# Starting the next front's norms and q, k, v projections between the last routing units, with each PSUM fill emptied in its own piece

### Which function is being tuned?

```python
h = rms_norm(x, attn_norm_w[l])
proj = h @ w_in[l]              # d_q, d_k, d_v, g_q+g_k, g_v, g_out (512 columns each), g_lr (16)
...                             # attention and GLA, each normalised per head
x = x + mix @ w_out[l]
h = rms_norm(x, ffn_norm_w[l])
# peer(h), in blocks of 128 tokens:
q = (xb @ w_q).reshape(tb, PEER_HEADS, 2, PEER_D_KEY // 2)
s = jnp.einsum('thcd,hckd->thck', q, sub_keys)
top_s, top_i = lax.top_k(s, kk)                      # kk = 16 of 128 keys in each of two books
cand = top_s[:, :, 0, :, None] + top_s[:, :, 1, None, :]
best_s, best_pos = lax.top_k(cand.reshape(tb, PEER_HEADS, kk * kk), kk)
gate = jax.nn.softmax(best_s, axis=-1)
act = jax.nn.gelu(jnp.einsum('td,thkd->thk', xb, u_tab[expert]), approximate=False)
x = x + jnp.einsum('thk,thkd->td', (gate * act), v_tab[expert])
```

### Which lines change?

The pieces of all fronts are put into one list, PARTS. From the piece of a front's last score or the start of its routing unit 5, whichever is later, the rest of it is merged with the next front's pieces below number 17: its two norms, the transposes of the normed tiles and the q, k, v products, six groups of two halves. The normed tile is written to the room of q and k (`dqk`), not of `mix`, since `mix` still holds scores; the norm waits for the front before to have its last score emptied, and ScalarE waits for the last routing unit only ahead of sources above 2. ScalarE empties every fill in the piece that fills it. In the opening front tile 0's steps move to lower pieces, its first routing unit from piece 20 to 18, the pieces emitted ahead of the slots from 25 to 23, and tile 1's products to other pieces. The due points are given anew.

```diff
-FRONT_ENDS = (112, 345, 601, 857)
-FIRST_UNITS = (None, 220, 476, 732)
+FRONT_ENDS = (125, 365, 621, 864)
+FIRST_UNITS = (None, 218, 474, 730)
 LEAD_ENDS = (-1, 14)
-LEAD_LOADS = (24, 60)
+LEAD_LOADS = (26, 62)
...
-            sources=PROJ_ORDER,
+            sources=(0, 1, 2, 3, 5, 4),
...
-        products |= {p: whole("in", j, 1) for j, p in enumerate((11, 13, 16, 21, 23, 25))}
-        products |= {14: whole("out", 0, 0), 15: whole("out", 1, 0), 18: whole("query", 0, 0),
-                     20: whole("query", 1, 0), 27: whole("query", 2, 0),
+        products |= {p: whole("in", j, 1) for j, p in enumerate((11, 15, 22, 24, 25, 26))}
+        products |= {12: whole("out", 0, 0), 13: whole("out", 1, 0), 16: whole("query", 0, 0),
+                     18: whole("query", 1, 0), 27: whole("query", 2, 0),
...
-        units = units_from(order, (20, 26, 33, 60, 65, 70, 76, 81))
+        units = units_from(order, (18, 25, 33, 60, 65, 70, 76, 81))
...
-            lr=((4, 0, 1), (16, 1, 2)),
-            qk=((6, 6, 6, 6, 7), (18, 18, 18, 18, 22)),
-            attn=((8, 8, 8, 8, 9, 9, 10, 11, 11), (9, 9, 9, 9, 10, 10, 11, 12, 12),
+            lr=((4, 0, 1), (11, 1, 2)),
+            qk=((6, 6, 6, 6, 7), (23, 23, 23, 23, 24)),
+            attn=((8, 8, 8, 8, 8, 8, 9, 9, 9), (9, 9, 9, 9, 9, 9, 10, 10, 10),
...
-            gla=((5, 5, 6, 6, 7, 8, 8, 9, 10, 10, 10, 10, 11, 11),
-                 (18, 18, 22, 25, 25, 26, 26, 27, 28, 28, 29, 30, 30, 31)),
-            sil=(10, 27),
-            finish=((12, 12, 12, 12, 12), steps(40, *range(5))),
-            mix=(13, 45),
-            adds={15: (0, 0), 16: (1, 0), 47: (0, 1), 49: (1, 1)},
-            stats=((16, 16, 17), (50, 51, 52)),
+            gla=((5, 5, 6, 6, 7, 7, 8, 8, 8, 9, 9, 9, 9, 9),
+                 (16, 16, 18, 23, 23, 23, 25, 27, 27, 28, 29, 30, 30, 31)),
+            sil=(9, 27),
+            finish=((10, 10, 10, 10, 10), steps(40, *range(5))),
+            mix=(11, 45),
+            adds={13: (0, 0), 14: (1, 0), 47: (0, 1), 49: (1, 1)},
+            stats=((14, 14, 15), (50, 51, 52)),
...
-            units=units, order=order, lam=(6, 7), alone=25, loads=loads, length=86, split=True)
+            units=units, order=order, lam=(6, 7), alone=23, loads=loads, length=86, split=True)
...
+    def merged(late, soon):
+
+        out, taken = [], 0
+        for n, group in enumerate(late, 1):
+            out.append(group)
+            while taken < len(soon) * n // len(late):
+                out.append(soon[taken])
+                taken += 1
+        return out
+
+    EARLY_PART, LATE_UNIT = 17, 5
+    sequence, ahead = [], 0
+    for k in range(FRONTS):
+        groups = groups_of(k)[ahead:]
+        if k + 1 == FRONTS:
+            sequence += groups
+            break
+        late_at = max(max(plans[k].scores), min(p for p, (n, _) in plans[k].units.items() if n == LATE_UNIT))
+        before = [group for group in groups if group[0][1] < late_at]
+        ahead = early(k + 1)
+        sequence += before + merged(groups[len(before):], groups_of(k + 1)[:ahead])
+    PARTS = [part for group in sequence for part in group]
...
-        h1 = mix
         work = sb("work", [P, 5 * D])
         dqk = work[:, 0:2 * D].rearrange("p (i c) -> p i c", i=HALF)
+        h1 = dqk
...
-            parts = (None for k in range(FRONTS) for _ in front(k))
+            fronts = [front(k) for k in range(FRONTS)]
+            parts = (next(fronts[k], None) for k, _, _ in PARTS)
...
-                    for kind, j, i, half in plan.products.get(p - 1, []):
+                    for kind, j, i, half in plan.products.get(p, []):
                         if kind == "in" and half == 1:
-                            if k and (j, i) == (0, 0):
+                            source = plan.sources[j]
+                            if k and source > 2:
                                 act.wait_ge(routed, k * QJ * HALF)
...
-                    for j, i in plan.scores.get(p - 1, []):
+                    for j, i in plan.scores.get(p, []):
...
-                        if p == plan.norm[i] + 3:
+                        if p == plan.norm[i] + 2:
                             empty_hT(k, i, "hT")
...
                             if i == 0:
                                 dve.wait_ge(attn_w_loaded, 16 * (l + 1))
+                                if k:
+                                    dve.wait_ge(act_filled, max(emptied(k - 1, "score", *unit)
+                                                                for unit in plans[k - 1].order))
```

More of the change, by code:

```diff
@@ L13 @@
 from contextlib import ExitStack
-from dataclasses import dataclass, field
+from dataclasses import dataclass
 import concourse.bass as bass
@@ L71 @@
     split: bool
-    act_order: list = field(default_factory=list)
-    dve_order: list = field(default_factory=list)
 class Count:
@@ L173, in steady @@
             qk=(steps(e, 8, 9, 10, 14, 15), steps(e, 10, 11, 12, 15, 16)),
-            attn=tuple(steps(e + 18 + 5 * s, 0, 1, 1, 2, 3, 4, 5, 7, 8) for s in range(ATTN_STEPS)),
+            attn=tuple(steps(e + 18 + 5 * s, 0, 1, 1, 2, 3, 4, 5, 7, 7) for s in range(ATTN_STEPS)),
             gla=tuple(steps(e + at, *range(14)) for at in (13, 27)),
@@ L210, in opening @@
-            sil=(10, 27),
-            finish=((12, 12, 12, 12, 12), steps(40, *range(5))),
-            mix=(13, 45),
-            adds={15: (0, 0), 16: (1, 0), 47: (0, 1), 49: (1, 1)},
-            stats=((16, 16, 17), (50, 51, 52)),
-            scores={19: [(0, 0)], 21: [(1, 0)], 30: [(2, 0)], 58: [(3, 0), (3, 1)], 61: [(0, 1)],
+            gla=((5, 5, 6, 6, 7, 7, 8, 8, 8, 9, 9, 9, 9, 9),
+                 (16, 16, 18, 23, 23, 23, 25, 27, 27, 28, 29, 30, 30, 31)),
+            sil=(9, 27),
@@ L216, in opening @@
+            finish=((10, 10, 10, 10, 10), steps(40, *range(5))),
+            mix=(11, 45),
+            adds={13: (0, 0), 14: (1, 0), 47: (0, 1), 49: (1, 1)},
+            stats=((14, 14, 15), (50, 51, 52)),
+            scores={17: [(0, 0)], 19: [(1, 0)], 30: [(2, 0)], 58: [(3, 0), (3, 1)], 61: [(0, 1)],
                     74: [(1, 1)], 75: [(2, 1)]},
-            units=units, order=order, lam=(6, 7), alone=25, loads=loads, length=86, split=True)
+            units=units, order=order, lam=(6, 7), alone=23, loads=loads, length=86, split=True)
@@ L219, in trunk @@
     plans = [opening()] + [steady() for _ in range(FRONTS - 1)]
[L221 to L246, removed]
-        return act, dve
@@ L249, in trunk, with groups_of @@
[L249 to L252, removed]
+    def groups_of(k):
+        groups = []
+        for p in range(plans[k].length):
+            products = plans[k].products.get(p, [])
+            for at in range(0, len(products), 2):
+                groups.append([(k, p, product) for product in products[at:at + 2]])
+            groups.append([(k, p, None)])
+        return groups
@@ new lines, in early @@
+    def early(k):
+        groups = groups_of(k)
+        return sum(group[0][1] < EARLY_PART for group in groups)
+    def merged(late, soon):
[17 more added lines that the diff above has]
+        sequence += before + merged(groups[len(before):], groups_of(k + 1)[:ahead])
@@ new lines, in trunk, with fills @@
+    PARTS = [part for group in sequence for part in group]
+    def fills(k, p):
+        act, dve, plan = [], [], plans[k]
+        act += [("lr", n) for n, (at, _, _) in enumerate(plan.lr) if at == p]
+        act += [("qkT", i, g) for i in range(HALF) if plan.qk[i][4] == p for g in range(2)]
+        for s, at in enumerate(plan.attn):
+            dve += [("qk", s, h, m) for h in range(2) if at[h] == p for m in range(2)]
+            act += [("aT", s, h) for h in range(2) if at[6] == p]
+            dve += [("pv", s)] * (at[7] == p)
+        for i, at in enumerate(plan.gla):
+            dve += [("gate", i)] * (at[0] == p)
+            act += [("gla", i, n) for n in range(2) if at[4] == p]
+            act += [("gla", i, 2)] * (at[7] == p)
+            dve += [("gq", i, s) for s in range(2) if at[9] == p]
+            dve += [("gu", i, 0)] * (at[10] == p)
+            dve += [("gu", i, 1), ("go", i)] * (at[12] == p)
+        act += [("score", j, i) for j, i in plan.scores.get(p, [])]
+        for i in range(HALF):
+            act += [("hT", i, g) for g in range(2) if plan.norm[i] + 2 == p]
+            act += [("mixT", i, g) for g in range(2) if plan.mix[i] == p]
+            act += [("h2T", i, g) for g in range(2) if plan.stats[i][2] == p]
+        return act, dve
@@ new lines, in trunk @@
+    act_fills, dve_fills = [], []
+    for k, p, product in PARTS:
+        if product is None:
+            act, dve = fills(k, p)
+            act_fills += [(k, *label) for label in act]
+            dve_fills += [(k, *label) for label in dve]
+        else:
+            kind, j, i, half = product
+            if half % 2:
+                label = (k, "wide", j, half // 2) if kind == "wide" else (k, kind, j, i)
```

(62 more changed lines are left out.)

### Where does the old version spend its time?

One profiled execution on the slowest core, in us unless ns is written; L12 is line 12 of the kernel. 1 busy time (PEld: TensorE's weight loads), 2 busy tenths in 40 slices (PEclk: granted clock), 3 DMA queues, 4 the chain that ended last, 5 costly groups with the idle time before them and its releaser, 6 DMA issues.

```text
span 3180.5 us, 34707 instructions
## 1 busy us (share of the span) xinstructions
PE 1984.1 (62%) x12208; PEld 895.9 (28%) x12208; DVE 2200.5 (69%) x5187; ACT 478.1 (15%) x791; POOL 1958.1 (62%) x2074
## 2 busy tenths in 40 slices
PE   7855654787865644886775554688775564444445
PEld 3532431333442311333352221233343231110111
DVE  2378488658567889557657878757856889855553
ACT  3221100223210001123210000122320001000000
POOL 0045666554656767656766677655665777777775
PEclk9977765897976655887886655698877665555555
DMA  8398999998999999999999999999999999999998
GB/s 312 132 357 317 404 407 405 341 350 322 378 405 407 396 408 409 382 379 391 386 405 390 397 408 409 383 405 372 352 406 387 409 405 409 409 409 410 409 408 332
DMA packets 362979, 1208.66 MB, mean 380 GB/s; under 512 B 38418, under 2 KB 38452, under 8 KB 362548
## 3 DMA queue, kind: packets, MB, share of 16 engines
q0 software_dynamic: 294912, 1073.87, 86.4%
q1 hardware_dynamic: 67892, 132.56, 11.3%
HBM read 1204.20 MB, written 2.10 MB: 379 GB/s over the span
## 4 chain that ended last, share of the span: by engine, by line
DMA 30%; PE 24%; DVE 17%; POOL 14%; issue 13%; ACT 3%; SPq 1%; DVEq 0%; POOLq 0%; ACTq 0%
DMA u_ring<-in_peer_u,experts 20%; DMA v_ring<-in_peer_v,v_index 9%; PE act_bank L1254 8%; POOL v_ring L644 7%; POOL u_ring L644 7%; PE peer_acc L1471 4%; DVE u_ring L1208 4%; PE dve_banks L1254 3%; PE act_bank L1296 2%; PE act_bank L1238 1%; PE act_bank L1339 1%; PE peer_acc L1254 1%; DVE work L942 1%; DVE xs L1154 1%; DVE work L931 1%
## 5 line engine op out<-in xcount | busy, mean ns | idle before, releaser
L1208 DVE SCALAR_TENSOR_TENSOR u_ring<-u_ring,h_bank 128x1024 f32<-128x1024 f32 x1024 | 1250.1, 1221 | 654.5 <-DMA u_ring<-in_peer_u,experts 627.7
L1471 PE MATMUL peer_acc<-v_ring,v_wts 128*32 128x256 f32 x8192 | 894.7, 536 | 862.8 <-DMA v_ring<-in_peer_v,v_index 829.2
L644 POOL DMA_INDIRECT v_ring<-in_peer_v,v_index x1024 | 978.0, 955 | 615.8 <-PE peer_acc L1471 362.4
L644 POOL DMA_INDIRECT u_ring<-in_peer_u,experts x1024 | 974.6, 952 | 590.4 <-issue 243.6
L1471 PEld LDWEIGHTS peer_acc<-v_ring,v_wts 128*32 128x32 f32 x8192 | 210.6, 130 | 1450.2 <-DMA v_ring<-in_peer_v,v_index 1151.4
L1254 PE MATMUL act_bank<-w_ring,hT 128*128 128x512 f32 x608 | 296.4, 633 | 8.9 <-ACT h L690 5.5
L1296 PE MATMUL act_bank<-hT,w_ring 128*128 128x256 f32 x640 | 174.7, 433 | 4.1 <-ACT work L690 4.1
L1254 PEld LDWEIGHTS act_bank<-w_ring,hT 128*128 128x128 f32 x608 | 116.2, 201 | 158.1 <-issue 158.1
L849 ACT ACTIVATE acts<-dots 128x16 f32<-128x16 f32 x64 | 13.8, 216 | 942.1 <-DVE u_ring L1208 942.0
L1296 PEld LDWEIGHTS act_bank<-hT,w_ring 128*128 128x128 f32 x640 | 136.9, 220 | 47.0 <-issue 23.8
L690 ACT ACTIVATE work<-act_bank 128x512 f32<-128x512 f32 x66 | 39.2, 594 | 585.2 <-PE act_bank L1254 287.5
(11 more groups left out here) (203 smaller groups left out, 1886.5 us busy)
## 6 DMA issues: line engine op xcount, KB each, us to landing
w_ring<-in_w_in SPq DMA_DIRECT2D x25, 2048.0 KB, 18.1
w_ring<-in_peer_w_q SPq DMA_DIRECT2D x18, 2048.0 KB, 19.7
w_ring<-in_w_out SPq DMA_DIRECT2D x10, 2048.0 KB, 18.7
u_ring<-in_peer_u,experts POOLq DMA_INDIRECT x1024
v_ring<-in_peer_v,v_index POOLq DMA_INDIRECT x1024
u_ring<-in_w_in SPq DMA_DIRECT2D x3, 2048.0 KB, 8.9
v_ring<-in_w_in SPq DMA_DIRECT2D x2, 2048.0 KB, 11.3
xs<-in_x SPq DMA_DIRECT2D x4, 512.0 KB, 11.3
```

The source lines that it names most:

```text
L644: pool.indirect_dma_start(ring[:, n % depth, :], None, table, bass.IndirectOffsetOnAxis(ap=rows, axis=0),).then_inc(landed[n % depth], 16)
L1208: tell(nc.vector.scalar_tensor_tensor(out=row, in0=row, scalar=1.0, in1=h_bank[:], op0=ALU.mult, op1=ALU.mult, accum_out=dots[:, c % 2, s: ...
L1471: ins = nc.tensor.matmul(peer_acc[j * COL_TILE:(j + 1) * COL_TILE, a * V_COLS:(a + 1) * V_COLS], v_wts[:, c % 2, s, :], v_ring[:, n % V_RI ...
```

### How long did it take before?

| | |
|---|---|
| time, median of 3 runs | 3180.66 us (3179.01 to 3183.5) |
| profiled execution, its time and span | 3182.28 us, 3180.5 us |
| DMA moved, mean rate | 1208.66 MB, 380 GB/s |
| share of 16 DMA engines by the gathers' queue | 86.4% |
| VectorE, TensorE, GpSimd, ScalarE busy | 69%, 62%, 62%, 15% |
| VectorE's dot products (L1208) | 1250.1 us busy, 654.5 us idle before them |
| TensorE's products with v rows (L1471) | 894.7 us busy, 862.8 us idle before them |
| mean granted TensorE clock | 0.701 of full speed |

### What was expected?

The prediction took DMA of the two expert gathers to bind the kernel at steady rate, with time lost only where that rate drops: 3180.7 - 20 (opening) - 23 (seams) = about 3137 us, between 3098 and 3178.

### What happened to the run time?

Change in run time: -0.83%.

| | before | after |
|---|---|---|
| time, median | 3180.3 us (3179.01 to 3183.5, 4 runs) | 3152.5 us (3147.72 to 3164.32, 4 runs) |
| ratio | | 0.9917, 95% interval 0.9887 to 0.9946 |
| profiled execution, its time and span | 3182.28 us, 3180.5 us | 3164.32 us, 3162.5 us |
| DMA, mean rate | 380 GB/s | 382 GB/s |
| VectorE, ScalarE, GpSimd, TensorE busy | 2200.5, 478.1, 1958.1, 1984.1 us | 2199.5, 479.7, 1954.9, 1989.3 us |

The work and the bytes are the same. The profiled execution of after is the slowest of its four, so its trace shows 18 of the 28 us.

The account below looks back on a forecast made before the run.

Parts of the forecast that it names:

- The seams, forecast 23 us: At the three seams between fronts: only a quarter of the 91 us lost there comes back, 23 us, VectorE's work being unchanged.
- the 91 us lost there: At the three seams between fronts: time lost because DMA runs below 409 GB/s, about 91 us.
- two reasons: At the seams: next front's early work no longer waits for the last routing unit; earlier emptying frees ScalarE's bank; 23 us together.
- The q, k, v products no longer wait: At the seams: norms, transposes and these products no longer wait for the last routing unit; part of the 23 us.
- The opening, forecast 20 us: Before the first gathers and shortly after: 15 us from fewer projections ahead of the first routing, plus 5 us at 240 to 280 us.
- two projections of tile 1: In the opening's chain of waits: 7.94 and 6.87 us, with fewer ahead of the first routing; their 15 us taken as gain.
- the further 5 us expected from 240 to 280 us: After the opening: 5 of the 16 us lost at 243 GB/s come back, because the opening front may end 13 slots later.
- The warning of the forecast: ScalarE blocks on TensorE ahead of GELU and routing exponentials; VectorE waits about 16.3 us more per seam: about 3210 us; slower, chance 0.12.

### Why the time fell within the range though one of its two halves was wrong

The forecast was 3137 us, from 20 us won in the opening and 23 us at the seams between fronts; 3152.5 us was measured, within its range of 3098 to 3178. So 28 us were won where 43 were forecast.

**Main cause.** The gain comes from the seams, and its largest single part from starting the next front's norms and transposes among the last routing units. The change was taken apart in steps, each adding one thing at a time to the kernel before. Emptying each fill in its own piece (with the norm's new room and the order q, k, v of the projections) gave 3173.5 us (ratio 0.9983, interval 0.9973 to 0.9992). With the new opening plan added it was 3168.5 us (0.9960, 0.9950 to 0.9970); with the weave added, 3151.4 us (0.9915, 0.9899 to 0.9932); with the new due points, the whole change, 3152.5 us (0.9917). So the weave is 17 us (14 by the ratios), the emptying and the opening plan 12 us together, and the due points nothing.

**The seams, forecast 23 us: the place was right, the size was a guess on the low side.** The forecast took a quarter of the 91 us lost there, a share that it worked out from no row. The profiled execution of the changed kernel, the slowest of its four, gained about 26 us at the three seams (9.1, 10.8 and 5.7 us, from the times at which its DMA engines had moved given amounts). With the due points of before, which leave the median the same, the profiled execution took 3152.5 us and gained 40 (22.0, 12.9 and 5.3). So the seams gave 26 to 40 us, and it is luck that this made up for a part of what the opening missed.

The forecast gave two reasons, and each shows at other seams. The weave acts at the first: without it TensorE stood 7.6 us at the first transpose of the next front, because VectorE's norm came behind the last routing unit, and products with v rows stood behind the transpose; VectorE in turn waited 34.7 us for the weights of the v rows and the GELU ahead of them. With the weave and otherwise the same kernel those waits were gone; with the new due points as well 17.3 us of them are left, where the kernel before had 33.6. With the emptying alone the second and third seams gained 9.3 and 5.8 us and the first only 3.9. "The q, k, v products no longer wait" was the weaker part of the reason: with norms and transposes alone woven in the kernel took 3157.7 us (0.9922, 0.9905 to 0.9939), 11 of the weave's 17 us. Crowding of TensorE, a natural next guess, is not shown to be the cause: busy for 39.08 and 39.37 of 40 us, it went with 404 and with 363 GB/s.

The Trainium skill, page "TensorE: Matmul & The Clock Gate", section "Architectural detail: the array is 16× 32×32, not 1× 128×128", states that ScalarE and VectorE take their instructions strictly in order. The trace agrees: without the weave ScalarE had the norm's factor ready at 568.34 us, but VectorE's multiplication by it started at 582.60 us, after the routing unit that ended at 578.88 us and the work queued between them.

**The opening, forecast 20 us: this step failed.** It counted two projections of tile 1 that the chain of waits named, 7.94 and 6.87 us, as time on the path that the change removes. Three such projections stood ahead of the first query product, and the change takes away one. The first named, of 7.94 us, was on the path: VectorE stood 6.96 us for an attention product queued behind it. But the new order puts tile 0's own last projection (8.88 us) in its place, after 6.90 us in which TensorE was idle and waited for VectorE's GLA operands. VectorE's wait became 11.88 us, and tile 0's output projection began at 113.70 us, where it had been 107.28. The second named ran while the norm ahead of the queries was computed: that norm ended at 128.61 us and the transposes behind it began at 129.90, so the projection itself held them up by at most 1.3 us, and a projection stands there after the change too. From the start of the output projection to the first query product it took 23.3 us instead of 28.2: before, ScalarE emptied the transposes of the queries' norm only at 134.32 us, behind a square of tile 1's q and k, which the new order puts later. So that product began at 136.96 us, where it had been 135.48. The routing behind it was 6 us shorter, and the first experts came 4.7 us earlier.

What was won by then was lost again. In the changed kernel VectorE stood 10.90 us for the indices of the first v gathers, since the TensorE product that gives them (201.96 us) came behind projections of tile 1; GpSimd waited up to 11.40 us for VectorE, and the first 50 MB had been moved 13.4 us later than in the kernel before. At 75 MB the lag was 2.2 us, at 160 MB 8.8 us again: from 280 to 320 us VectorE was busy for 38.10 of 40 us (28.88 before). So the further 5 us expected from 240 to 280 us moved 40 us on: 336 GB/s there instead of 243, then 325 instead of 392. The wait for the indices, 10.2 to 11.5 us, is in every run with the new opening plan and in none with the old.

**The warning of the forecast came true, but in the opening.** It was that ScalarE, emptying in the piece of the fill, would block on TensorE ahead of the routing exponentials. With that emptying under the old order of pieces the first experts came after 174.3 us of waiting instead of 161.4: ScalarE stood at unfinished products for 8.18 us ahead of the attention exponentials, for 20.98 us ahead of the norm of the queries, and for 4.00 us ahead of the first routing unit's exponential. The new order brings the wait for experts to 156.7 us, so the opening plan mainly repairs what the emptying costs there; of the kernel's time it is worth 5 us (3173.5 to 3168.5). At the first seam VectorE's waits for v weights fell from 25.1 to 9.3 us (longest 16.3 and 7.2), the opposite of the warning.

**Open.** The emptying, the norm's new room and the order of the projections were not tried apart, so which of them wins at the second and third seams is not shown. At 160 MB the two kernels with the new opening and no weave are 5.7 and 6.0 us behind, the three with it 8.8 to 10.7; why the weave costs something there was not looked into. Nor was the weave tried without the emptying, which needs another order of the shared bank.

### What carries over to other kernels?

A product that the chain of waits names is not thereby time that a new order removes: look at what will stand in its place, and at what the engine behind it waits for anyway, here tile 0's own last projection and a norm. Where in-order engines hand work round in a ring, start the next stage's serial head (a norm and its transposes) among the last steps of the stage before; the heavy products mattered less. Pacing belongs to an order: the new due points cost nothing with the weave, and 34 us without it (3202.9 against 3168.5 us).

### What was not expected?

The due points that came with the change are harmless only beside the weave: with the fronts one after another they made the kernel 0.7% slower than before. The run fits a front squeezed between a later start and an earlier first routing unit (93 slots from 125 to 218, where 108 lay between 112 and 220), but this was not tried apart. The changed kernel also seems to vary more from one execution to the next, 16.6 us over four runs against 4.5 us over four of the kernel before and 8.5 us over thirteen others.
